# Gate and up weights of the experts as 2 MB transfers into pairs of slots, with a ring of 20 slots in place of 22

## The edit

A gate or up transfer is now 2 MB: eight k-tiles of one half of the matrix, 16 KB in one run for each partition in HBM, which go to two slots that are two apart (8 KB a partition in each), so that the gate and up slots of a quarter still lie side by side. The quarters are taken in another order, so that two quarters in a row use one transfer of gate and one of up. The ring has 20 slots; the two that it gives up hold two rows of constants at the end. A transfer of gate or up waits until both of its slots are free, and TensorE waits for a whole half of gate and up before its first quarter. The order of the first loads between the steps of the stage before changes too.

```diff
             def k_tile(q, k):
-                return q % 2, q // 2 * 4 + k
+                return q // 2, q % 2 * 4 + k
 
-            NSLOT = 22
+            NSLOT, ROOM = 20, 22
             NP = 8 + FT
-            SLOT = [4, 5, 6, 7, 12, 13, 14, 15, 20, 21, 16, 17, 18, 19, 0, 1, 2, 3, 10, 11, 8, 9]
+            SLOT = [4, 5, 6, 7, 12, 13, 14, 15, 16, 17, 18, 19, 0, 1, 2, 3, 8, 9, 10, 11]
...
                 if m < 8:
-                    half, t0 = k_tile(q, 0)
-                    src = we_gu[kind][visit(o), half, :, t0:t0 + 4, :].rearrange("c t f -> c (t f)")
-                    sp.dma_start(ring[:, s, :], src).then_inc(s_we[m], 16)
+                    assert m % 4 < 2 and slot(o, m + 2) == s + 2
+                    src = we_gu[kind][visit(o), m // 4, :, :, :].rearrange("c (x t) f -> c x (t f)", x=2)
+                    sp.dma_start(ring[:, s:s + 3:2, :], src).then_inc(s_we[m], 16)
...
                     for q in range(4):
+                        if q < 2:
+                            pe.wait_ge(s_xT, 2 * j + q + 1)
                         if q % 2 == 0:
-                            pe.wait_ge(s_xT, 2 * j + q // 2 + 1)
-                        for kind in (GATE, UP):
-                            pe.wait_ge(s_we[2 * q + kind], 16 * o + 16)
+                            for kind in (GATE, UP):
+                                pe.wait_ge(s_we[2 * q + kind], 16 * o + 16)
...
                     sp.wait_ge(s_wou, PIECES)
-                    for m in range(8):
+                    for m in (0, 1, 4, 5):
                         load(sp, 0, m)
                     sp.wait_ge(s_res, 8 * HT)
-                    load(sp, 0, 8)
                     for j in range(HT, TT):
                         sp.wait_ge(s_h2s[j], 16)
-                    load(sp, 0, 10)
-                    for m in range(2):
-                        load(sp, 1, m)
+                    for m in (8, 10):
+                        load(sp, 0, m)
                     sp.wait_ge(s_h2, TT)
                     for j in range(HT, TT):
                         sp.wait_ge(s_x1[j], 16)
-                    for m in range(2, 6):
+                    for m in range(2):
                         load(sp, 1, m)
                     sp.wait_ge(s_ids, 1)
                     sp.wait_ge(s_g2, 1)
-                    for m in range(6, 9):
+                    for m in (4, 5):
                         load(sp, 1, m)
...
                     for r in range(NSLOT, NP * E):
-                        released(r - NSLOT)
-                        if r % NP < 8:
-                            load(sp, r // NP, r % NP)
-                        elif r % 2 == 1:
-                            load(sp, r // NP, r % NP - 1)
+                        m = r % NP
+                        if m < 8:
+                            if m % 4 < 2:
+                                released(r - NSLOT + 2)
+                                load(sp, r // NP, m)
+                        elif m % 2 == 0:
+                            released(r - NSLOT)
+                            released(r - NSLOT + 1)
+                            load(sp, r // NP, m)
```

More of the change, by code:

```diff
@@ L1531, in hybrid_layer @@
             KB = 1024
-            ring = place("ring", [P, NSLOT, D], F32, 0)
+            ring = place("ring", [P, ROOM, D], F32, 0)
             LAST_FREE = NP * (E - 1) - (NSLOT - NP)
             free_slot = [SLOT[(LAST_FREE + n) % NSLOT] for n in range(NSLOT - NP)]
-            frow, prow, pjunk = ring[:, free_slot[8], :], ring[:, free_slot[9], :], ring[:, slot(E - 1, 0), :]
+            frow, prow, pjunk = ring[:, NSLOT, :], ring[:, NSLOT + 1, :], ring[:, slot(E - 1, 0), :]
             hot = place("hot", [P, 2 * TT, P], F32, 64 * KB)
@@ L1542, in hybrid_layer @@
             iid = place("iid", [P, TT, 2], I32, 95 * KB + 256)
-            place_at[0] = NSLOT * 8 * KB
+            place_at[0] = ROOM * 8 * KB
             gix, gws = place("gix", [P, NI], U32), place("gws", [P, NI])
@@ L1553, in hybrid_layer @@
             assert NI * 4 <= 384
-            TEMP_END = NSLOT * 8 + 17
+            TEMP_END = ROOM * 8 + 17
             g2row = place("g2row", [P, HALF_ROW], F32, TEMP_END * KB)
```

## What the kernel has to compute

```python
# 1024 tokens, D_MODEL 2048, 32 experts of width 512, 2 experts a token
def expert_block(args):
    xb, e = args
    hb = jax.nn.silu(xb @ w_gate[e]) * (xb @ w_up[e])   # w_gate, w_up: (32, 2048, 512)
    return hb @ w_down[e]                                # w_down: (32, 512, 2048)
...
contrib = out[dest] * g_sorted[:, None]
return jnp.zeros((t, d), h2d.dtype).at[tok_sorted].add(contrib)
```

## Baseline

| what | value |
|---|---|
| time, median of 3 | 2743.7 us (2742.18 to 2746.2) |
| the profiled execution's own time | 2738.9 us |
| its span in the profile | 2737.2 us |
| TensorE (PE) busy | 2527.8 us, 92% |
| matmuls of gate and up (L1695) | 697.7 us for 3136 |
| matmuls of down (L1709) | 349.3 us for 1568 |
| read from HBM | 657.60 MB |
| weights of the experts, issue to landing | 29.6 to 31.6 us, median |

### Profiler output for the unedited kernel

How to read it: one execution, slowest core, us unless ns; L and a number is a source line. 1 busy time by engine, 2 the same in 40 slices (tenths; PEclk the granted TensorE clock), 3 DMA queues, 4 the chain that set the end, 5 groups by cost and what they waited for, 6 DMA issues and landing times.

```text
span 2737.2 us, 30526 instructions
## 1 busy us (share of the span) xinstructions
PE 2527.8 (92%) x11856; PEld 1514.5 (55%) x11856; DVE 1298.7 (47%) x1514; ACT 598.1 (22%) x851; POOL 303.2 (11%) x504
## 2 busy tenths in 40 slices
PE   4999999999999887999996799999999898989894
PEld 3577888888768776778885333333333333333331
DVE  4379999999785687544335221222122121221124
ACT  4122222222212295323343000000000000000003
POOL 0000000000121121010000111111111111111112
PEclk8999999999999998999998799999999999999997
DMA  9833333333585563745545999999939998899986
GB/s 331 315 118 106 97 112 99 101 112 99 179 280 192 198 222 105 263 148 179 190 131 229 399 409 411 358 399 404 407 125 412 414 408 322 311 417 401 409 325 251
DMA packets 233452, 710.93 MB, mean 260 GB/s; under 512 B 26266, under 2 KB 120618, under 8 KB 184790
## 3 DMA queue, kind: packets, MB, share of 16 engines
q1 hardware_dynamic: 186624, 555.56, 52.6%
q0 software_dynamic: 36736, 123.18, 14.5%
q10 hardware_dynamic: 9996, 30.86, 3.0%
HBM read 657.60 MB, written 70.86 MB: 266 GB/s over the span
## 4 chain that ended last, share of the span: by engine, by line
PE 37%; DMA 21%; DVE 1%; ACT 1%; issue 0%; POOL 0%; ACTq 0%; DVEq 0%; POOLq 0%; SPq 0%
DMA ring<-in_w_down_dram 19%; PE ps L1695 14%; PE ps L1709 8%; PE ps L1915 4%; PE ps L1917 4%; PE ps L1916 4%; DMA h_d<-xa 1%; PE ps L1718 1%; PE ps L1635 0%; DVE tmp L2161 0%; PE ps L1930 0%; PE ps L1727 0%; DMA xrow<-h_d,tix 0%; DVE hidT L2454 0%; PE ps L1660 0%
## 5 line engine op out<-in xcount | busy, mean ns | idle before, releaser
L1695 PE MATMUL ps<-ring,xT 128*64 128x512 f32 x3136 | 697.7, 601 | 39.8 <-DMA ring<-in_w_up_dram 38.3
L1695 PEld LDWEIGHTS ps<-ring,xT 128*64 128x64 f32 x3136 | 231.6, 139 | 498.0 <-issue 493.9
L1709 PE MATMUL ps<-ring,hidT 128*64 128x512 f32 x1568 | 349.3, 596 | 14.8 <-DMA ring<-in_w_down_dram 7.5
L2449 DVE TENSOR_TENSOR hb<-ps,gsl 128x256 f32<-128x256 f32 x49 | 20.8, 424 | 668.0 <-ACT gsl L2124 668.0
L741 PE MATMUL ps<-hh,wih 128*128 128x512 f32 x1056 | 330.3, 394 | 6.1 <-DVE wil L729 6.1
L741 PE MATMUL ps<-hh,wil 128*128 128x512 f32 x1056 | 331.3, 394 | 0.0
L741 PE MATMUL ps<-hl,wih 128*128 128x512 f32 x1056 | 329.3, 393 | 0.0
L1113 DVE SCALAR_TENSOR_TENSOR acc<-u,vcur,acc 128x1024 f32<-128x1024 f32 x240 | 308.3, 1284 | 7.8
L2124 ACT ACTIVATE gsl<-ps 128x256 f32<-128x256 f32 x49 | 18.9, 385 | 1079.3 <-PE ps L1695 1079.3
L1709 PEld LDWEIGHTS ps<-ring,hidT 128*64 128x64 f32 x1568 | 107.6, 137 | 222.6 <-issue 190.3
L741 PEld LDWEIGHTS ps<-hh,wih 128*128 128x128 f32 x1056 | 199.0, 189 | 54.4 <-DVE wil L729 6.9
(11 more groups left out here) (385 smaller groups left out, 2856.7 us busy)
## 6 DMA issues: line engine op xcount, KB each, us to landing
ring<-in_w_gate_dram SPq DMA_DIRECT2D x128, 1024.0 KB, 29.6
ring<-in_w_up_dram SPq DMA_DIRECT2D x128, 1024.0 KB, 31.6
ring<-in_w_down_dram SPq DMA_DIRECT2D x64, 2048.0 KB, 31.3
wm<-in_w_mod_dram POOLq DMA_DIRECT2D x88, 512.0 KB, 4.0
wraw_i<-in_w_in_dram SPq DMA_DIRECT2D x72, 512.0 KB, 3.8
wraw_o<-in_w_out_dram SPq DMA_DIRECT2D x128, 256.0 KB, 3.4
wmA<-in_w_mod_dram SPq DMA_DIRECT2D x32, 512.0 KB, 8.2
u<-in_w_mod_dram POOLq DMA_DIRECT2D x24, 512.0 KB, 4.6
```

Of the source, the lines that this page charges most:

```text
L1695: last = pe.matmul(ps[BLK * a:BLK * a + BLK, BANK_GU:BANK_GU + FE], xT[:, t, h, :], ring[:, s:s + 2, c0:c0 + FE // 2], start=(q + k == 0), ...
L1709: last = pe.matmul(ps[BLK * a:BLK * a + BLK, BANK_D + 512 * n:BANK_D + 512 * n + 512], hidT[:, t, h, :], ring[:, slot(o, 8 + d), c0:c0 + 512],
```

## Timing with the edit

The edit cost 1.1% of the run time.

The changed kernel takes 2774.18 us (median of 4, 2770.55 to 2782.12) against 2744.95 us of the kernel before (median of 4): slower by 1.08%, ratio 1.0108 with a 95% interval of 1.0091 to 1.0126.

The account below looks back on a forecast made before the run. The experts' last 1200 us were taken as limited by TensorE and the DMA engines in turn. Lost lookahead 12.5, coarser wait 2.5, less 3 at the head, gave +12 us: 2755 us, between 2740 and 2768; slower by over 0.2%: 0.65.

Parts of the forecast that it names:

- Fewer slots: Expert stage: 2 slots fewer take 2.1 MB, 5.1 us, of stock from each DMA-bound stretch; 10 to 15 us, 12.5 counted.
- The coarser wait: Ends of DMA-bound stretches: 6.9 us of gate and up left after the landing, not 3.4; 4 to 6 us, 2.5 counted.
- The rate of the DMA engines: Expert weight loads: engines already full at 410 GB/s, so longer runs in HBM bring no rate worth naming.
- The rival that they bring 3%: Whole 2 MB blocks lift the rate 3%, giving back up to 24 us, ending at 2732 us; faster by over 0.2%: 0.17.
- The head: Before the first gather: 2 MB of loads now issued behind the store it waits for; worth up to 5 us, 3 counted.

## Afterwards

### Why the prediction was wrong

The change cost 29 us, 1.08%, where 12 us were forecast, and the time of 2774 us lies above the range. The main cause is two losses of like size that both arise where the DMA engines set the pace: an expert with one item keeps TensorE busy for 22.5 us, while its 12.6 MB of weights take 31 us at 410 GB/s (an estimate). There are four stretches of such experts. The smaller ring makes the weights land 14.1 us later over the last three of them, and the wait for a whole half, with the lower clock that follows some of its waits, leaves TensorE 14.5 us more behind the last landings of all four; that is the 28.6 us by which the expert stage grew. Each part was also built alone. With the ring of 20 slots alone the kernel took 2762.1 us against 2745.4 us, and its expert stage was 14.4 us longer. With nothing but TensorE waiting for a whole half of gate and up (4 MB) before the first quarter of it, the kernel took 2756.6 us, and the stage was 11.8 us longer. With both, and transfers still of 1 MB, it took 2774.3 us, and the stage was 23.8 us longer.

**Fewer slots: right, a little small.** The forecast was 5.1 us (2.1 MB at 410 GB/s) for each stretch that starts with the ring full, for two stretches and part of a third, 12.5 us in the sum. With the ring alone the loss was 4.7, 4.8 and 4.9 us: the size for one was right, and the early stretch counts in full, since it too follows a time with the ring full. With 18 slots the stage was 32.0 us longer up to the 48th item, so the loss goes about with the slots that are missing.

**The coarser wait: the step that failed.** The forecast said that half of gate and up, 6.9 us, is left after the landing in place of 3.4 us, that of this "about 2 us reach the last down part, 4 to 6 us over the stretches", and it entered 2.5 us in the sum by taking half as hidden. The wait alone cost 11.8 us. Three things were wrong in the term. First, nothing was hidden: before, 13.5 us passed from the last landing of up weights to the end of the item at three of the ends (15.1 us at the first), and with the wait for a half 16.0 us at full clock, and all of the difference showed at the end of the stretch. Second, there are four ends, since the stretch that starts with the first loads ends in the same way (2.5 us), where the forecast had two or three. Third, the granted clock was put at nothing. Where the last half of a stretch ran at the lower clock for part of its time, 17.5 to 18.9 us passed in place of 16.0. That is about 3 us of the 11.8 with the wait alone, and about 6 us of the 28.6 in the change, an estimate from the lengths of those halves (7.09 us at full clock; 8.4, 8.8 and 10.0 us in the change).

Only the last half of a stretch counts in this way. Behind a wait of 6.71 us in the middle of a stretch the mean granted clock was 0.71 over ten microseconds, between the full 2.4 GHz and 1.2 GHz, and 32 matmuls took 9.88 us in place of 7.09; but the next wait was 1.24 us, and the weights of that stretch went on landing 16.1 to 16.4 us later than before (15.1 once), with no growth from one expert to the next. So the gate and up matmuls were busy 11.9 us longer over the stage, and only about half of that is lost time. With the ring alone they were busy 7.1 us longer, and the loss was still about the missing bytes over the rate.

The Trainium skill describes the fall of the clock in "TensorE: Matmul & The Clock Gate", section "HAM oscillation — how this bites in real kernels": a loop that waits for DMA between short bursts of matmuls starts each burst at the low clock. This case's trace agrees for the long waits, with the 9.88 us behind the wait of 6.71 us; behind waits of 3 to 4 us it holds for most halves but not for all (7.09 us behind one of 3.54 us).

**The rate of the DMA engines: right.** No gain was expected from 16 KB runs in HBM, since the engines were full at 410 GB/s; the full windows of after moved 412 and 408 GB/s. The rival that they bring 3% falls. With 20 slots the weights landed no later with 2 MB transfers than with 1 MB. With 22 slots they landed 0.7 to 1.2 us later for each of three stretches, so there the larger transfers may cost a little; the forecast had no term for it, and the cause stays open. The Trainium skill, in "DMA: Bandwidth & Descriptors", section "Bandwidth", gives a transfer of 1 MB that GpSimd issues 78% of the peak and one of 16 MB 97%. No run here times a transfer by itself; with some 12 MB in flight (31 us from issue to landing at 410 GB/s, an estimate) the step from 1 to 2 MB changed no rate in this trace.

**The head: right on the store, wrong on what it buys.** 3 us were credited for 2 MB of loads that are issued behind the stores of the normed rows. The last store did land 4.8 us sooner, counted from the end of the logits (44.0 in place of 48.8 us). But the gather also needs the tables of the items, and the matmuls that build them ended at 47.8 us before and 47.7 us after. So the gather started 0.3 us sooner, and up to the first gate matmul it took 62.00 us before and 61.82 us after: nothing.

### What to carry to other kernels

In a kernel that swings between a compute limit and a DMA limit, the depth of the buffer has a price for every swing: the missing bytes divided by the rate, each time the buffer was full before. Making transfers larger did not help here, where the queue already kept the DMA engines full; it made the consumer wait for more bytes and gathered its short waits into longer ones. A coarser wait costs at the end of each stretch that the DMA engines limit, by the work left after the last landing, and not at every wait inside: count the ends, that of the first stretch among them, and take nothing as hidden unless something runs beside it. Then add the clock for the last group of each stretch: look at how long matmuls take behind waits of that length in the trace you have.

### What the runs showed of the hardware that was not expected

The same 32 gate and up matmuls take 7.04 to 7.09 us at full clock and 8.4 to 10.0 us behind most waits of 2.5 us or more, but not always: behind a wait of 3.54 us, in a run that only added the wait for a half, they took 7.09 us, and behind one of 2.67 us, in the run with 20 slots, 8.78 us. So the cost of one wait can't be read from its length alone. And the first 1470 us of the kernel, the same in all versions but for where things lie, varied in time by several microseconds between profiles (the first gate matmul started between 1531.6 and 1545.0 us), which is why stages were compared from their own start.
